# Attention kernel for one core: a step's weights are turned ahead of the first logits of the next pair of heads

## The chip, the core and the metric

The kernel runs on one core of a Trainium2 chip. The core has TensorE (PE in the rows: matmuls and transposes, which are matmuls against an identity), VectorE (DVE), ScalarE (ACT), GpSimd (POOL) and SyncE (SP, which here only issues DMAs). The metric is the device time of one launch in microseconds, as the median of several runs; a smaller number is better.

## The reference

Two layers are computed on a sequence of 1024 rows of width 1024 in float32. Each layer is attention followed by a mixture of experts:

```
u = rmsnorm(x);  proj = u @ w_in           # columns for four mixers A, B, C, D of 4 heads of width 64
A: causal attention from low-rank latents, with a rotary part
B: three dilated windows, merged by their softmax denominators, ALiBi
C: causal attention, logits += running sum of log sigmoid(forget gate)
D: sliding window of 128, grouped keys, ALiBi, a sink logit per head in the denominator only
h = x + [A | B | C | D] @ w_o
y = h + experts(rmsnorm(h))                # top group, then the top 2 of 8 experts in it
```

For each head an attention is: logits q.k, plus a bias from a table, the maximum of a row, the exponential, the sum of the exponentials as denominator, and the weights times the values. The kernel does this in blocks of 128 queries. Its weights come out with queries in the partitions, and the product with the values needs keys there, so each 128x128 block of weights is turned on TensorE.

## The kernel before, in words

A layer is a projection, the attention (function `attend`), and the routing with the experts. The change is in the attention, in the program of TensorE.

The attention goes over eight pairs of heads: pairs 0 and 1 belong to mixer B, 2 and 3 to A, 4 and 5 to C (the forgetting one), 6 and 7 to D (the window). A pair is cut into steps (`plan_steps`). Pairs 0 to 5 have six steps, k = 0 to 5, with query blocks 0 and 1, 2 and 3, then 4, 5, 6 and 7 alone. A causal block sees all blocks up to its own, so for both heads together step 3 has 12 blocks of weights, step 4 has 14 and step 5 has 16, while step 0 has only 6. Pairs 6 and 7 have four steps of 8 blocks at most. That makes 44 steps a layer.

The engines take turns on a step:

- TensorE, `logits` (L1423): the products of queries and keys, into banks 0 to 3. `AHEAD = 2`: the logits of step i + 2 are made in TensorE's turn i. They wait until VectorE has read the logits of step i + 1 (`logits_biased`), and the first step of a pair also waits until VectorE has moved the last quarter of that pair's turned queries and keys out of its bank (`heads_out`, L1596).
- VectorE, `bias_and_max` (L1642, and L1607 with L1616 for the forgetting mixer, L1649 for the sink floor of the window): adds the bias and takes the maximum. It writes the biased logits to `weights`.
- ScalarE, `exponentials` (L1536).
- TensorE, `transpose_weights` (L1434): turns the weights in groups of at most four blocks, a bank for each group.
- ScalarE (even groups, L1544) and VectorE (odd groups, L1658), `weights_out`: copy the turned groups out of their banks.
- TensorE, `values` (L1453): the products with the values, one step later, for step i - 1.

In steps 0 to 3 of a pair TensorE also turns a quarter of the next pair's queries and keys (`transpose_heads`, L1372 and L1376), and VectorE moves it out (L1596).

The turned groups, the turned heads and the turned denominators share three banks in a ring (`RING = 3`). The order of the ring is fixed by `plan_ring`: an entry takes the bank of the entry three places ahead of it, and TensorE waits until that one has been copied out (`ring_emptied_scalar` or `ring_emptied_vector`). Around step 4 of a pair the ring holds, in a row: the three groups of step 3 (ScalarE, VectorE, ScalarE), the last heads (VectorE), the four groups of step 4. So the first group of step 4 waits for the second group of step 3, the second group for the third group of step 3 by ScalarE, the third for the heads by VectorE, the fourth for the first group of step 4 by ScalarE.

Each engine runs its own program in the order in which it is written. ScalarE's order in a turn is: the first group of this step, the exponentials of the step two ahead, the third group of this step:

```
            for n in range(0, len(st.groups), 2):
                weights_out(st, n)
                if n == 0 and st.i + AHEAD < len(steps):
                    exponentials(steps[st.i + AHEAD])
```

VectorE's order in a turn is `bias_and_max` for the step two ahead, then the odd groups of this step, then the heads. GpSimd multiplies finished heads by their inverted denominators (L1316) when a DMA has spread these, and adds tables of the forgetting mixer (L1496).

## Time and profile before

| | us |
|---|---|
| median of 3 runs | 1819.93 (1818.78 to 1822.55) |
| the profiled execution | 1819.68 |
| its span, first to last instruction | 1817.7 |
| TensorE busy | 1717.8 (95%) |
| VectorE busy | 903.6 (50%) |
| ScalarE busy | 508.9 (28%) |
| attention's turning of weights, L1434, 984 matmuls | 131.2 busy |
| attention's products with the values, L1453, 1968 matmuls | 126.6 busy |
| attention's logits, L1423, 704 matmuls | 130.3 busy |

The busy times are sums over the span of one execution. The time of an execution is 1.98 us longer than its span. In the timelines further down, a run of matmuls of one line is merged to one row with its count, and a row's end reaches a little over the start of the next, as TensorE's matmuls are pipelined and their ends modelled; what a part of the program takes is read from start to start.

### The profile page before, as it was taken

Reading aid. Unit: us, or ns where it says so; the run is one execution under the profiler, and the core shown is the slowest. Engines: PE = TensorE matmul, PEld = TensorE weight load, DVE = VectorE, ACT = ScalarE, POOL = GpSimd, SP = SyncE. Lnnn points to the kernel's source line nnn. Section 1 sums busy time; section 2 is a strip of 40 time slices with the busy share of each in tenths; the row PEclk is TensorE's granted clock in tenths of the full one; section 3 lists DMA queues with packets and bytes.
Section 4 is the critical chain, followed back from the end, with each engine's and each line's share of the span. In section 5 each row is a group of like instructions: output and inputs, shape, how many; then the busy total and the mean of one; then the engine's idle time right before and its main releaser. Section 6 shows DMA issues by size and latency. Waiting matters only on the chain. (4 is left out here: it accounts for less than half of the span.)

```text
span 1817.7 us, 28939 instructions
## 1 busy us (share of the span) xinstructions
PE 1717.8 (95%) x10796; PEld 929.8 (51%) x10796; DVE 903.6 (50%) x2249; ACT 508.9 (28%) x1276; POOL 339.2 (19%) x336
## 2 busy tenths in 40 slices
PE   8999999999899899999999999999999998999991
PEld 4555556767555433333455555576675554333331
DVE  3645446667757522121386463556666663222124
ACT  2122026666422211111121210566663131111110
POOL 0036611020100111111101563111101001111110
PEclk9999999999999999999999999999999999999996
DMA  8010100203351699999673001002036238999998
GB/s 358 1 70 1 58 1 19 60 19 123 117 224 67 233 412 423 423 421 412 279 270 122 12 24 35 7 14 65 30 112 244 87 125 324 411 424 425 420 391 324
DMA packets 83097, 344.75 MB, mean 190 GB/s; under 512 B 14801, under 2 KB 24977, under 8 KB 58385
## 3 DMA queue, kind: packets, MB, share of 16 engines
q1 hardware_dynamic: 67120, 294.11, 40.8%
q0 software_dynamic: 11520, 33.57, 4.6%
q10 hardware_dynamic: 4320, 15.23, 2.2%
q8 instruction: 88, 1.44, 0.3%
q14 instruction: 49, 0.39, 0.1%
HBM read 313.34 MB, written 37.91 MB: 193 GB/s over the span
## 5 line engine op out<-in xcount | busy, mean ns | idle before, releaser
L599 PE MATMUL banks<-r_win,r_tile 128*128 128x384 f32 (+1 forms) x704 | 245.9, 497 | 0.0
L2355 PE MATMUL banks<-r_win,r_proj 128*32 128x512 f32 (+1 forms) x1104 | 199.6, 599 | 9.5 <-DMA extra<-in_w 3.6
L1536 ACT ACTIVATE r_win<-r_win 128x256 f32<-128x256 f32 (+7 forms) x256 | 177.9, 697 | 34.6 <-DVE r_win L1616 19.5
L599 PEld LDWEIGHTS banks<-r_win,r_tile 128*128 128x128 f32 x704 | 132.5, 190 | 97.3 <-issue 32.6
L2851 DVE SCALAR_TENSOR_TENSOR r_proj<-banks,rs,r_proj 128x256 f32<-128x256 f32 x40 | 19.4, 484 | 287.8 <-ACT r_proj L2476 287.8
L2355 PE MATMUL banks<-r_proj 128*32 128x512 f32 (+1 forms) x608 | 155.4, 594 | 0.0
L1423 PE MATMUL banks<-r_win 64*128 64x512 f32 (+3 forms) x704 | 130.3, 488 | 17.8 <-DVE r_win L1596 11.9
L599 PE MATMUL banks<-r_win,r_proj 128*128 128x384 f32 (+1 forms) x384 | 135.7, 496 | 0.0
L1434 PE MATMUL banks<-fixed,r_win 128*128 128x128 f32 x984 | 131.2, 279 | 2.5 <-ACT r_win L1544 2.4
L1434 PEld LDWEIGHTS banks<-fixed,r_win 128*128 128x128 f32 x984 | 105.1, 140 | 46.7 <-issue 36.3
L1453 PE MATMUL banks<-r_win,r_proj 128*64 128x128 f32 x1968 | 126.6, 277 | 0.0
L1544 ACT ACTIVATE r_win<-banks 128x512 f32<-128x512 f32 (+1 forms) x148 | 84.4, 572 | 117.4 <-PE banks L1434 117.4
L881 DVE SCALAR_TENSOR_TENSOR r_proj<-banks,rxs,extra 128x384 f32<-128x384 f32 (+3 forms) x100 | 56.4, 578 | 119.1 <-PE banks L599 119.1
L1453 PEld LDWEIGHTS banks<-r_win,r_proj 128*64 128x64 f32 x1968 | 105.7, 137 | 14.6 <-issue 12.8
L2355 PEld LDWEIGHTS banks<-r_win,r_proj 128*32 128x32 f32 (+1 forms) x1104 | 54.5, 113 | 113.5 <-issue 106.9
L689 ACT ACTIVATE extra<-banks,rxs 128x384 f32<-128x384 f32 (+1 forms) x44 | 23.7, 591 | 307.0 <-PE banks L599 277.8
L2370 PE MATMUL banks<-r_win,r_proj 128*32 128x512 f32 (+1 forms) x552 | 101.7, 595 | 0.7 <-ACT r_proj L2481 0.7
L2355 PE MATMUL banks<-extra,r_proj 128*32 128x512 f32 x288 | 100.5, 600 | 0.0
L599 PEld LDWEIGHTS banks<-r_win,r_proj 128*128 128x128 f32 x384 | 72.4, 190 | 53.4 <-issue 16.8
L2476 ACT ACTIVATE r_proj<-banks,rs 128x256 f32<-128x256 f32 x40 | 19.0, 476 | 281.6 <-PE banks L2355 281.6
L881 DVE SCALAR_TENSOR_TENSOR extra<-banks,rxs,extra 128x384 f32<-128x384 f32 (+1 forms) x88 | 53.5, 629 | 79.9 <-PE banks L599 79.7
L2098 POOL DMA_INDIRECT r_proj<-residual,rs x40 | 40.8, 1020 | 280.2 <-PE banks L2339 221.5
(297 smaller groups left out, 2832.6 us busy)
## 6 DMA issues: line engine op xcount, KB each, us to landing
r_win<-in_w SPq DMA_DIRECT2D x87, 1024.0 KB
r_proj<-in_w SPq DMA_DIRECT2D x54, 1024.0 KB
r_tile<-in_w SPq DMA_DIRECT2D x35, 1024.0 KB
extra<-in_w SPq DMA_DIRECT2D x16, 1024.0 KB
r_win<-in_w_in_quarters SPq DMA_DIRECT2D x16, 768.0 KB, 9.1
r_proj<-in_w_o SPq DMA_DIRECT2D x2, 4096.0 KB, 14.3
residual<-r_tile ACTq DMA_DIRECT2D x16, 512.0 KB, 4.7
r_proj<-expert_rows SPq DMA_DIRECT2D x8, 1024.0 KB, 13.5
```

What stands on the lines that cost most here:

```text
L599: mm = pe.matmul(bk[bank_of(G, n)][:, 0:COLS[ph]], rows[:, k, :], w[ph][name][:, k, :], start=(k == 0), stop=(k == HK - 1))
L689: return nc.scalar.activation(out, bk[bank][:, a:b], ACT.Copy, scale=s.rxs[:, t, 2:3])
L881: done = v.scalar_tensor_tensor(out=out, in0=bk[bank_of(G, product)][:, a:b], scalar=s.rxs[:, t, 2:3], in1=kept[row][:, a:b], op0=ALU.mult ...
L1423: mm = pe.matmul(bk[2 * it.j + it.bank + c // 512][:, 0:cw], qT[x][rows, qb * P:(qb + 1) * P], kT[x][rows, at + c:at + c + cw], start=True ...
L1434: mm = pe.transpose(bank[:, b * P:(b + 1) * P], weights[st.slot][:, (at + b) * P:(at + b + 1) * P], s.ident[:, :])
L1453: mm = pe.matmul(O[HD * it.j:HD * (it.j + 1), qb % HALF * P:(qb % HALF + 1) * P], pm[st.m][:, it.kb0 + b, v0:v0 + HD], pT[st.i % 2][:, (it ...
L1536: nc.scalar.activation(p, p, ACT.Exp, bias=top, scale=-1.0, accum_out=den[:, x, it.j, it.qb:it.qb + 1]).then_inc(g.ex.sem, 1)
L1544: nc.scalar.activation(pT[st.i % 2][:, at * P:(at + count) * P], ring_bank("w", (st.i, n))[:, 0:count * P], ACT.Copy).then_inc(g.ra.sem, 1)
L2098: nc.gpsimd.indirect_dma_start(out=xg[n % 2], out_offset=None, in_=s.h_dram, in_offset=bass.IndirectOffsetOnAxis(ap=slot_rows[:, col:col + ...
L2355: mm = pe.matmul(bk[2 + j][at, 0:2 * F].rearrange("p (c n) -> p c n", c=2), xT[j][:, k, at], w13[c][:, :, k, :], start=(k == 0), stop=(k = ...
L2370: mm = pe.matmul(bk[6 + b][at, :], hidT[j][:, k, at], w2[c][:, k, 512 * b:512 * b + 512], start=(k == 0), stop=(k == F // P - 1))
L2851: v.scalar_tensor_tensor(out=hid[j], in0=bk[2 + j][:, F:2 * F], scalar=slot_gates[:, col:col + 1], in1=sil[j], op0=ALU.mult, op1=ALU.mult) ...
```

## The change

TensorE's program makes the logits of the step two ahead and turns the weights of the present step. Before, the logits came first (but for the very first step of a layer). Now, where the step two ahead is the first of a pair, the weights of the present step are turned first and the logits come behind them. With six steps to a pair this is so in step 4 of pairs 0 to 5 and in step 2 of pair 6: seven places a layer, fourteen in all. They are called the first to the seventh place from here on; the first is where pair 1 begins, the seventh where pair 7 begins. Nothing is added or removed, and the programs of the other engines are the same as before.

```
--- before.py
+++ after.py
@@ -1469,12 +1469,14 @@
         s.last_product(3)
         logits(steps[1])
         for st in steps:
-            if 0 < st.i and st.i + AHEAD < len(steps):
-                logits(steps[st.i + AHEAD])
+            after = steps[st.i + AHEAD] if st.i + AHEAD < len(steps) else None
+            weights_first = after is not None and (st.i == 0 or after.k == 0)
+            if after is not None and not weights_first:
+                logits(after)
             for n in range(len(st.groups)):
                 transpose_weights(st, n)
-            if st.i == 0:
-                logits(steps[AHEAD])
+            if weights_first:
+                logits(after)
             if st.i > 0:
                 values(steps[st.i - 1])
             for pair, q in heads_at(st):
```

TensorE at the second place, before: the last heads have been turned just ahead of these rows, the logits (L1423) are those of pair 2's first step, the turned weights (L1434) those of pair 1's step 4, and L1453 the values of its step 3.

```order
L1423 MATMUL banks<-r_win 128x128 [waits logits_biased,ring_emptied_vector]
L1423 MATMUL banks<-r_win 128x128
L1423 MATMUL banks<-r_win 128x256 x2
L1434 MATMUL banks<-fixed,r_win 128x128 [waits ring_emptied_vector,weights_ready]
L1434 MATMUL banks<-fixed,r_win 128x128 x3
L1434 MATMUL banks<-fixed,r_win 128x128 [waits ring_emptied_scalar,weights_ready]
L1434 MATMUL banks<-fixed,r_win 128x128 x3
L1434 MATMUL banks<-fixed,r_win 128x128 [waits ring_emptied_vector,weights_ready]
L1434 MATMUL banks<-fixed,r_win 128x128 x3
L1434 MATMUL banks<-fixed,r_win 128x128 [waits ring_emptied_scalar,weights_ready]
L1434 MATMUL banks<-fixed,r_win 128x128
L1453 MATMUL banks<-r_win,r_proj 64x128 [waits ring_emptied_vector,ring_emptied_scalar]
```

The same place on TensorE after the change:

```order
L1434 MATMUL banks<-fixed,r_win 128x128 [waits ring_emptied_vector,weights_ready]
L1434 MATMUL banks<-fixed,r_win 128x128 x3
L1434 MATMUL banks<-fixed,r_win 128x128 [waits ring_emptied_scalar,weights_ready]
L1434 MATMUL banks<-fixed,r_win 128x128 x3
L1434 MATMUL banks<-fixed,r_win 128x128 [waits ring_emptied_vector,weights_ready]
L1434 MATMUL banks<-fixed,r_win 128x128 x3
L1434 MATMUL banks<-fixed,r_win 128x128 [waits ring_emptied_scalar,weights_ready]
L1434 MATMUL banks<-fixed,r_win 128x128
L1423 MATMUL banks<-r_win 128x128 [waits logits_biased,ring_emptied_vector]
L1423 MATMUL banks<-r_win 128x128
L1423 MATMUL banks<-r_win 128x256 x2
L1453 MATMUL banks<-r_win,r_proj 64x128 [waits ring_emptied_vector,ring_emptied_scalar]
```

The four logits, with their wait for `ring_emptied_vector`, have moved behind the fourteen turned blocks, whose four groups keep their own waits. At the seventh place there are two groups of four blocks, and both move ahead of the logits.

ScalarE at the same place, which is alike before and after: the third group of step 3 (the second row with L1544 here) stands behind the exponentials of step 5 (L1536 of 1024 columns), the first group of step 4 follows it, and then the exponentials of pair 2's first step.

```order
L1544 ACTIVATE r_win<-banks 128x512 [waits values_summed,ring_filled]
L1536 ACTIVATE r_win<-r_win 128x1024 [waits logits_biased] x2
L1544 ACTIVATE r_win<-banks 128x512 [waits ring_filled]
L1544 ACTIVATE r_win<-banks 128x512 [waits values_summed,ring_filled]
L1536 ACTIVATE r_win<-r_win 128x128 [waits logits_biased] x2
L1536 ACTIVATE r_win<-r_win 128x256 [waits logits_biased] x2
L1544 ACTIVATE r_win<-banks 128x512 [waits ring_filled]
```

Nothing has moved on this engine; its second row with L1544 is the copy for which the second group of step 4 waits.

## Rows read from the trace of the kernel before

**Rows 1.** TensorE and others over the first layer's attention (us, busy us, count; granted clock; DMA).

```profile
257.00:483.00 226.00, 211.38 (x2032) 152.63 (x2030) 148.87 (x447) 147.52 (x378) 35.01 (x25) 1.00 0.15 49
```

**Rows 2.** TensorE's waits in the same stretch: us in total, times, longest.

```profile
PE banks L1423 <- DVE r_win L1596: 5.9, 7, 0.9
```

**Rows 3.** Timeline at the second place: start, duration, engine, line, operation, count, [idle].

```profile
318.31 0.66 PE L1372 MATMUL banks<-fixed,r_proj 128*128 128x128 f32 x4
...
319.00 0.75 DVE L1596 TENSOR_SCALAR r_win<-banks,gain_qk 128x512 f32<-128x512 f32 x1 [0.30 <-PE banks L1372]
...
319.29 0.58 ACT L1544 ACTIVATE r_win<-banks 128x512 f32<-128x512 f32 x1
...
319.81 0.93 PE L1423 MATMUL banks<-r_win 64*128 64x128 f32 x8 [0.84 <-DVE r_win L1596]
...
320.67 1.84 PE L1434 MATMUL banks<-fixed,r_win 128*128 128x128 f32 x14
...
320.88 0.29 DVE L1642 CUSTOM_DVE_ANT_0 r_win<-banks,extra 128x128 f32<-128x128 f32 x1 [1.12 <-PE banks L1423]
...
321.65 0.42 DVE L1642 CUSTOM_DVE_ANT_0 r_win<-banks,extra 128x256 f32<-128x256 f32 x1
...
322.44 1.53 PE L1453 MATMUL banks<-r_win,r_proj 128*64 128x128 f32 x24
...
323.90 1.34 PE L1423 MATMUL banks<-r_win 64*128 64x384 f32 x6
```

**Rows 4.** Timeline at the first place.

```profile
288.06 1.06 ACT L1544 ACTIVATE r_win<-banks 128x512 f32<-128x512 f32 x2
...
288.78 1.28 PE L1434 MATMUL banks<-fixed,r_win 128*128 128x128 f32 x10 [1.19 <-ACT r_win L1544]
...
289.99 1.53 PE L1453 MATMUL banks<-r_win,r_proj 128*64 128x128 f32 x24
```

**Rows 5.** Timeline at the fifth place.

```profile
412.22 0.58 ACT L1544 ACTIVATE r_win<-banks 128x512 f32<-128x512 f32 x1
...
412.56 0.29 DVE L1607 CUSTOM_DVE_ANT_0 r_win<-banks,r_proj 128x128 f32<-128x128 f32 x1 [1.12 <-issue]
...
413.80 0.35 DVE L1616 CUSTOM_DVE_ANT_0 r_win<-banks,r_proj,r_win 128x128 f32<-128x128 f32 x1
...
414.15 1.53 PE L1453 MATMUL banks<-r_win,r_proj 128*64 128x128 f32 x24
...
415.61 0.59 PE L1423 MATMUL banks<-r_win 64*128 64x384 f32 x2
```

**Rows 6.** Timeline at the sixth place.

```profile
443.60 0.57 ACT L1544 ACTIVATE r_win<-banks 128x512 f32<-128x512 f32 x1
...
444.23 0.29 DVE L1642 CUSTOM_DVE_ANT_0 r_win<-banks,r_win 128x128 f32<-128x128 f32 x1 [1.12 <-PE banks L1423]
...
445.49 1.28 POOL L1316 TENSOR_TENSOR r_tile<-r_tile,r_win 128x512 f32<-128x512 f32 x1 [12.78 <-DMA r_win<-denominators]
...
445.66 1.12 DVE L1649 SCALAR_TENSOR_TENSOR r_win<-early_tab,r_win 128x2 f32<-128x2 f32 x1
...
445.79 1.53 PE L1453 MATMUL banks<-r_win,r_proj 128*64 128x128 f32 x24
...
446.82 0.51 ACT L1536 ACTIVATE r_win<-r_win 128x256 f32<-128x256 f32 x1 [0.74 <-DVE r_win L1649]
...
447.25 1.13 PE L1423 MATMUL banks<-r_win 64*128 64x256 f32 x8
...
448.32 0.87 PE L1434 MATMUL banks<-fixed,r_win 128*128 128x128 f32 x6
```

**Rows 7.** Timeline at the seventh place.

```profile
460.78 1.62 DVE L1596 TENSOR_SCALAR r_win<-banks,gain_qk 128x512 f32<-128x512 f32 x2 [0.24 <-PE banks L1376]
...
465.58 0.27 PE L1402 MATMUL banks<-fixed,r_win 128*8 128x128 f32 x1 [0.16 <-DVE r_win L1673]
```

**Rows 8.** The floor instruction of line 1649: shortest, median, longest ns.

```profile
L1649 DVE SCALAR_TENSOR_TENSOR r_win<-early_tab,r_win x32: 162/164/1269, 444.8 to 1370.8; 128x2 f32<-128x2 f32 x32
```

## The prediction

> **What bounds the kernel now.** I read first the table of stretches for the first layer's attention: TensorE is busy for 211.38 of 226 us, far longer than VectorE (148.87) or ScalarE (147.52) [rows 1]. So the attention is TensorE's own program plus the gaps in it, and a gap that goes is worth its length, if nothing else is late just behind it. The granted clock there is 1.00, which is the level of 2.4 GHz, so no stretch of it runs at half speed. Second, the list of TensorE's waits: its logits wait for VectorE's moving of the heads (L1596) seven times, 5.9 us in all, 0.84 each [rows 2]. These seven are the seven places of the change. The second layer has the same seven, so the change aims at 11.8 us. Third, the timelines at the places, to see what would be late next.
>
> At the second place [rows 3] the last heads are turned at 318.31 for 0.66 us, VectorE moves them out from 319.00 to 319.75, and the logits start at 319.81, 0.06 after. TensorE stands still for 0.84 us, with a row of weights behind the logits that is ready. The distances, from start to start, are: logits 0.86 (319.81 to 320.67), fourteen turned blocks 1.77 (to 322.44), values 1.46 (to 323.90), and then the next logits. The reader should look at a fourth row too: ScalarE's copy at 319.29, which ends at 319.87. It empties the bank for the second group of the weights of step 4.
>
> **The change part by part.** No instruction is added or taken away, and no DMA is moved. What moves is four logits per place, behind 14 turned blocks (8 at the seventh). I take each place by itself, as the difference in the start of the next piece of TensorE's work that no longer waits. Three delays are used. From VectorE's end to TensorE: 0.06 (319.75 to 319.81). From TensorE's end to VectorE: 0.14 (the logits end at 320.74, VectorE starts at 320.88). From ScalarE's end to TensorE: 0.14, from the first place, where the first of two copies ends 0.58 after 288.06, at 288.64, and TensorE goes on at 288.78 [rows 4].
>
> *Second and third place.* Turning starts as soon as the heads are turned, but only the first group of four blocks (about 0.5) gets through: the second waits for ScalarE's copy, 319.87 + 0.14 = 320.01. From there ten blocks take 1.21 (288.78 to 289.99 [rows 4]), to 321.22, and the logits 0.86, so the values start at 322.08 instead of 322.44: 0.36 gained, of 0.84. The third group waits for VectorE's move of the heads, ended at 319.75, and costs nothing. Next is the wait of the logits behind the values, which need VectorE to be through with the moved logits. VectorE took from 320.88 to 321.65 + 0.42 = 322.07, that is 1.19. Now the logits end at 322.15, VectorE starts at 322.29, is through at 323.48, and TensorE may go on at 323.54. The values end at 322.08 + 1.46 = 323.54. It is a tie; the 0.36 stands. The third place repeats the second to 0.01 us. Bounds: a gain of 0.84, none.
>
> *First place.* Here ScalarE is late for another reason, and the trace of before already shows the wait: TensorE stood still for 1.19 us ahead of the second group, until ScalarE's copy [rows 4]. That wait ends at 288.78 in either order. Before, the logits lay ahead of it and were hidden in it; now they come after the ten blocks. So the values start 0.86 later, a loss of 0.86, and both bounds are near it, since nothing that ScalarE waits for has moved.
>
> *The general rule of a place.* Before, the values start 0.86 + 1.77 = 2.63 after the start of the logits. Now they start 1.21 + 0.86 = 2.07 after ScalarE's copy reaches TensorE. The swap gains when that copy ends less than 0.42 us after the old start of the logits, and loses else. At the second place it ends 0.06 after.
>
> *Fifth place.* Pair 4's forgetting bias makes VectorE slower (two instructions for a row of blocks), so ScalarE's exponentials of step 5 and its copy behind them are late: the copy ends at 412.22 + 0.58 = 412.80 [rows 5]. The second group starts at 412.94, the values at 415.01 instead of 414.15: 0.86 lost. Then VectorE: from 412.56 to 413.80 + 0.35 = 414.15 it takes 1.59 for this mixer's first step. The moved logits end at 415.08, VectorE runs from 415.22 to 416.81, TensorE may make the next logits at 416.87. The values end at 416.47, so a new wait of 0.40 opens, and the next logits start at 416.87 instead of 415.61. The loss is 1.26. Bounds: 0.86 if VectorE's work overlaps better, 1.26.
>
> *Fourth place.* TensorE's and ScalarE's times are those of the second, so the values start 0.36 earlier, but the new pair is the first of the forgetting mixer and VectorE takes 1.59, not 1.19. In the second place's numbers: VectorE is through at 322.29 + 1.59 = 323.88, the next logits at 323.94 instead of 323.90 [rows 3, 5]. That is a loss of 0.04: the gain is eaten up. Bounds: a gain of 0.36, a loss of 0.04.
>
> *Sixth place.* ScalarE's copy ends at 444.17 [rows 6]; second group at 444.31, values at 446.38 instead of 445.79, 0.59 lost. VectorE's first step of the window took from 444.23 to just ahead of 445.66, some 1.40. Now the logits end at 446.45, VectorE runs from 446.59 to 447.99, the next logits start at 448.05 instead of 447.25: 0.80 lost. One more is late here. The third group of step 4 lies behind the new pair's exponentials on ScalarE, and those wait for VectorE's second floor (L1649). In before they start at 446.82, and with the copy behind them (two of 0.50, one of 0.57) they take 1.57. Now the floor ends at 447.99 + 0.17 (its median is 0.164 [rows 8]), ScalarE starts at 448.20, its copy ends at 449.77 and reaches TensorE at 449.91. Step 5's second group would start at 448.05 + 1.07 + 0.50 = 449.62 and waits for it. Before, it started at 448.32 + 0.50 = 448.82. The loss is 1.09. Bounds: 0.59 and 2.04, the latter if the floor instruction keeps its long time.
>
> That long time: L1649 took 1.12 us at 445.66 instead of 0.16, and ended when GpSimd's multiply, 445.49 to 446.77, did [rows 6]. I take 0.17 for the moved one, as it now falls behind GpSimd's multiply, which nothing has moved. The Trainium skill says on its page "SBUF — State Buffer", in "Who interferes with whom", that a VectorE instruction with two SBUF inputs shares a port with a GpSimd instruction that reads SBUF, and that whichever starts second is blocked until the first is done; the trace agrees, with an end 0.01 us after GpSimd's. By that rule the sum below stands; without it, with 1.12 as the price of the instruction wherever it falls, it would be 1.9 us more.
>
> *Seventh place.* Two groups only, and VectorE moves two quarters of heads, 460.78 to 462.40, so the logits started at 462.46 [rows 7]. The eight turned blocks fill the gap nearly exactly. But TensorE's next wait but one is for the inverted denominators at 465.58, which VectorE makes behind the bias of the moved logits, and TensorE was already waiting 0.16 for it. The logits do not start earlier than 462.46, so neither does that; what TensorE gains ahead of it, it waits there. I take nothing gained, and 0.09 lost, for the logits that now begin when the eight blocks are done. Bounds: nothing, 0.09.
>
> *Sum.* A layer: + 0.86 - 0.36 - 0.36 + 0.04 + 1.26 + 1.09 + 0.09 = 2.62 us, and 5.24 us for two, as the second layer's waits are the same. Behind the attention all engines meet before the experts, and every load of expert weights is issued after that, so I let the delay pass to the end in full. The profiled execution took 1819.68 (span 1817.7 and 1.98 around it), which gives 1824.9. It lies 0.25 below the median shown; against the median of 1819.93 it is 1825.2, 0.29% slower.
>
> **The rivals.**
>
> *The copy by ScalarE does not hold the second group.* Then the whole turning fits the gap. At the second place all fourteen blocks would follow the heads (turned by about 318.9) and the values would start at 318.9 + 1.77 + 0.86 = 321.5, the gap of 0.84 gained. That holds for four places (first, second, third, sixth); VectorE's 1.59 leaves about half of it at the fourth and the fifth, the seventh gives none: 4 x 0.84 + 2 x 0.4 = 4.2 a layer, 8.3 for two, 1811.6. It decides from the point where ScalarE's copies end some 0.4 to 1.4 us earlier than they do. Against it: the 1.19 us for which TensorE waits for just that copy at the first place [rows 4], and the bank's order in the ring. For it: only one of the seven places shows the wait, in the others the logits hid it.
>
> *The losses are taken up later.* In before TensorE waits for other engines at several points of a layer. If the losing places' delays met a wait that ends at a fixed time, as at the seventh place, the sum would fall to about nothing: 1820. For it: the gains of two places and the losses of three are of one size. Against it: each wait in the attention hangs on TensorE's own earlier work, so it moves along.
>
> *The floor instruction stays long*, or the new wait of the fifth place comes at the fourth and the third too: 1827.1.
>
> **How the numbers follow.** A measurement of this kernel can tell about 0.2%, 3.6 us, from no change. The forecast at 1825.2 has 0.68, with a range of its own from 1822.3 (each place at its lower loss but for the gains as worked out) to 1827.1. The absorbed case has 0.13, the free copy 0.10, the long floor 0.05, and 0.04 are left for what I have not seen, on both sides. Slower by over 0.2%: nearly all of the forecast and the long floor, 0.71. Within 0.2%: the absorbed case and the low end of the forecast, 0.17. Faster: 0.12. The range from 1820.5 to 1827.5 holds the forecast, the long floor and a part of the absorbed case.
>
> **What would show it.** In the profile of the changed kernel, TensorE's wait for L1596 ahead of the logits is gone from the first six places, and in its stead there is a wait ahead of L1434's second group, released by ScalarE's L1544. The turning can start some 0.9 ahead of the old start of the logits and its first group takes 0.5, so this wait is about 0.6 at the second to fourth place (from 319.4 to 320.01), 1.9 at the fifth, 1.6 at the sixth and 3.1 at the first. The logits behind the values wait for VectorE for 0.4 at the fifth place, none at the second. L1649 has lost its long instance at the sixth place. From the second to the third place's values the distance is as before; from the start of the attention to the end of the fifth place it has grown. Wrong would be: no wait of L1434 for ScalarE at the second place (then the first rival), or an attention that is 2.6 us longer and a total that is not.

## The result, and where the time went

The changed kernel takes 1829.78 us, the median of six runs (1826.71 to 1833.45), against 1819.36 for the kernel before, timed beside it (six runs, 1818.4 to 1823.83). The ratio is 1.0053, with a 95% interval from 1.0041 to 1.0065: 9.6 us slower, with 7.5 to 11.8 as its interval. The forecast was 5.2 us slower. Its direction came, its size did not, and the time lies above the range. The profiled execution of the changed kernel took 1828.85 us, 9.17 more than that of before, so what its trace shows is of the size that is asked for.

Lines of the attention from 1472 on stand two further down in the changed kernel: L1544 is L1546 now, L1596 is L1598, L1642 is L1644, L1607 and L1616 are L1609 and L1618, L1649 is L1651, L1658 is L1660, L1667 is L1669, L1673 is L1675. The page of the changed kernel (busy us, share, count; then the granted clock in 40 slices; then a group: busy, mean ns, idle ahead of it with what ended most of it):

```profile
PE 1724.4 (94%) x10796; PEld 935.4 (51%) x10796; DVE 902.0 (49%) x2249; ACT 509.6 (28%) x1276; POOL 338.7 (19%) x336
...
PEclk9999999999999899999999999999999998999996
...
L1434 PE MATMUL banks<-fixed,r_win 128*128 128x128 f32 x984 | 133.0, 280 | 16.0 <-ACT r_win L1546 15.3
```

TensorE is 6.6 us longer busy, though it does the same instructions: a part of them ran at a lower clock. The row of the clock has an 8 in its 14th and in its 34th slice (594 to 639 and 1507 to 1553 us), where the routing is, and 9 all through the attention. In the kernel before it has a 9 in both of these slices, but the page of the fastest kernel below has the same two 8s, so they do not go with the loss. A slice is 45.7 us long, and a fall of a few microseconds does not show in its tenth, so this row must not be read as "the attention is undisturbed" (see below). And the turning of weights (L1434) waits 15.3 us for ScalarE in the two layers. TensorE's waits in the first layer's attention, from 255 to 488 us (us in all, times, longest), say the same:

```profile
PE banks L1434 <- ACT r_win L1546: 7.7, 7, 3.1
PE banks L1402 <- DVE r_win L1675: 3.1, 3, 1.6
PE banks L1423 <- DVE r_win L1644: 2.7, 2, 1.6
...
PE banks L1423 <- DVE r_win L1618: 1.0, 2, 0.7
...
PE banks L1385 <- DVE r_win L1660: 0.5, 1, 0.5
```

The seven waits for the heads, 5.9 us in all [rows 2], are gone, and the waits for ScalarE's copy have grown from 1.2 us (the one of the first place [rows 4]) to 7.7. The wait of L1402 was 2.1 us before; the 1.0 more is that of the seventh place, where the prediction expected it. The last two rows are of waits behind the moved logits, for VectorE. The one of L1385 stands in no step of the prediction.

The second place in the changed kernel (timeline: start, duration, engine, line, operation, count, [idle before]):

```profile
320.12 0.66 PE L1372 MATMUL banks<-fixed,r_proj 128*128 128x128 f32 x4
320.66 0.63 PE L1434 MATMUL banks<-fixed,r_win 128*128 128x128 f32 x4
...
321.10 1.07 ACT L1546 ACTIVATE r_win<-banks 128x512 f32<-128x512 f32 x2
...
321.82 1.28 PE L1434 MATMUL banks<-fixed,r_win 128*128 128x128 f32 x10 [0.53 <-ACT r_win L1546]
323.03 0.93 PE L1423 MATMUL banks<-r_win 64*128 64x128 f32 x8
323.89 1.31 PE L1453 MATMUL banks<-r_win,r_proj 128*64 128x128 f32 x20
```

One group of four blocks goes ahead, the second waits for ScalarE, ten blocks and the logits follow. All of this is as forecast. The last heads start 1.81 later than in before (320.12 against 318.31 [rows 3]), the values 1.45 later (323.89 against 322.44): 0.36 gained at this place.

In the same way each place is read as the growth of the distance between the two traces at its end. In the profiled execution (us):

| place | forecast | layer 1 | layer 2 |
|---|---|---|---|
| first | +0.86 | +1.47 | +3.68 |
| second | -0.36 | -0.36 | -0.36 |
| third | -0.36 | -0.36 | -0.36 |
| fourth | +0.04 | +0.40 | +0.05 |
| fifth | +1.26 | +1.26 | +1.26 |
| sixth | +1.09 | +1.06 | +1.41 |
| seventh | +0.09 | +0.10 | +0.10 |
| after the seventh | none | none | +1.08 |
| sum | +2.62 | +3.57 | +6.86 |

The layers together lose 10.43 instead of 5.24. Ahead of the first layer's attention the trace is 0.34 late already, between the two attentions it gets 2.14 back, and behind the second it loses 0.6 more. The sum of these is 9.2. So this total agrees with the median's 9.6 in part by chance, as the 2.14 do not come again in a second profile (below).

**The first place, first layer.** From 287 to 294 us:

```profile
289.12 1.28 PE L1434 MATMUL banks<-fixed,r_win 128*128 128x128 f32 x10 [3.11 <-ACT r_win L1546]
290.34 0.93 PE L1423 MATMUL banks<-r_win 64*128 64x128 f32 x8
...
291.19 1.53 PE L1453 MATMUL banks<-r_win,r_proj 128*64 128x128 f32 x24
...
292.52 1.02 DVE L1660 COPY r_win<-banks 128x512 f32<-128x512 f32 x2
...
293.26 0.41 PE L1385 MATMUL banks<-fox,fixed 128*128 128x32 f32 x2 [0.54 <-DVE r_win L1660]
```

The values start 0.86 later, as forecast: 1.20 (291.19 less 289.99 [rows 4]) less the 0.34 that was there. But the next piece of TensorE's program here is not logits. It is the sums of the forget gates (L1385), which go through the ring too, and their bank is emptied by VectorE's copy of a group of turned weights. In VectorE's program that copy stands behind the bias of the moved logits, so it now starts at 292.52. In the kernel before it started at 289.45 and nobody waited for it:

```profile
289.45 1.08 DVE L1658 COPY r_win<-banks 128x512 f32<-128x512 f32 x2 [1.10 <-PE banks L1434]
...
291.45 0.41 PE L1385 MATMUL banks<-fox,fixed 128*128 128x32 f32 x2
```

The forget sums start 1.81 later, 1.47 of it made here. That is 0.61 more than was forecast.

**The first place, second layer.** The granted clock fell. The same six microseconds in the changed kernel and in the kernel before (stretch; busy us of TensorE, weight load, VectorE, ScalarE, GpSimd; granted clock; DMA):

```profile
1186.00:1192.00 6.00, 6.00 (x40) 5.02 (x41) 2.06 (x10) 1.91 (x9) 3.02 (x3) 0.51 0.01 3
```

```profile
1186.00:1192.00 6.00, 6.00 (x54) 4.68 (x51) 1.74 (x6) 1.63 (x5) 1.25 (x2) 1.00 0.00 0
```

TensorE is busy for all six microseconds in both, but at 0.51, the level of 1.2 GHz, where before it was 1.00, the level of 2.4. The rows of the changed kernel at that place:

```profile
1185.85 2.37 PE L1434 MATMUL banks<-fixed,r_win 128*128 128x128 f32 x10 [3.11 <-ACT r_win L1546]
...
1188.14 1.65 PE L1423 MATMUL banks<-r_win 64*128 64x128 f32 x8
1189.73 2.55 PE L1453 MATMUL banks<-r_win,r_proj 128*64 128x128 f32 x24
```

Behind a standstill of 3.11 us the ten blocks take 2.29 from start to start instead of 1.22 in the first layer, the logits 1.59 instead of 0.85, the values 2.48 instead of 2.07. These three are 2.2 us longer, with the wait for the ring (0.61 in the first layer) hidden in the slow values. The same standstill stands in the first layer, and there the clock stayed at 1.00.

**Behind the seventh place, second layer.**

```profile
1374.66 1.26 POOL L1316 TENSOR_TENSOR r_tile<-r_tile,r_proj 128x512 f32<-128x512 f32 x1 [8.44 <-DMA r_proj<-denominators]
1374.70 1.25 DVE L1669 TENSOR_TENSOR r_win<-r_win 128x8 f32<-128x8 f32 x1
...
1376.33 0.27 PE L1402 MATMUL banks<-fixed,r_win 128*8 128x128 f32 x1 [1.62 <-DVE r_win L1675]
```

An instruction of VectorE on eight columns, 0.17 us elsewhere, took 1.25 and ended when GpSimd's multiply did. TensorE waited 1.62 for what follows it. In the kernel before, VectorE's had started 0.10 ahead of GpSimd's, not 0.04 behind it, and TensorE waited 0.54:

```profile
1367.15 0.17 DVE L1667 TENSOR_TENSOR r_win<-r_win 128x8 f32<-128x8 f32 x1
1367.25 1.27 POOL L1316 TENSOR_TENSOR r_tile<-r_tile,r_proj 128x512 f32<-128x512 f32 x1 [7.88 <-DMA r_proj<-denominators]
...
1367.70 0.27 PE L1402 MATMUL banks<-fixed,r_win 128*8 128x128 f32 x1 [0.54 <-DVE r_win L1673]
```

This is the rule of the Trainium skill ("SBUF — State Buffer", "Who interferes with whom") that the prediction cited for the floor instruction of the sixth place; the 1.25 us here agree with it. The prediction asked only whether the one meeting that it saw would go, not where a new one would come.

**Behind the seventh place, first layer.** The table has "none" here, but the place is not quiet. The kernel before had a meeting of the same kind there, the longest instance of the floor instruction (the 1269 ns of [rows 8]), and TensorE waited behind it:

```profile
471.76 1.26 POOL L1316 TENSOR_TENSOR r_tile<-r_tile,r_proj 128x512 f32<-128x512 f32 x1 [8.31 <-DMA r_proj<-denominators]
471.77 1.27 DVE L1649 SCALAR_TENSOR_TENSOR r_win<-early_tab,r_win 128x2 f32<-128x2 f32 x1
...
473.50 0.27 PE L1402 MATMUL banks<-fixed,r_win 128*8 128x128 f32 x1 [1.64 <-DVE r_win L1673]
```

In the profiled execution of the changed kernel they met again (1.24 us at 475.68). In a second profile of it they did not, and 1.10 us came back:

```profile
476.29 0.17 DVE L1651 SCALAR_TENSOR_TENSOR r_win<-early_tab,r_win 128x2 f32<-128x2 f32 x1
...
476.92 0.27 PE L1402 MATMUL banks<-fixed,r_win 128*8 128x128 f32 x1 [0.54 <-DVE r_win L1675]
```

### The profile page after: what moved, and what is told of

The parts are those of the page before. It is cut to its first block and busy times, and to the rows that moved or that the text cites. A ratio compares the mean times of both kernels' runs of the same rounds, so it can differ in the third digit from the quotient of the medians.

```text
span 1826.9 us, 28939 instructions
## 1 busy us (share of the span) xinstructions
PE 1724.4 (94%) x10796; PEld 935.4 (51%) x10796; DVE 902.0 (49%) x2249; ACT 509.6 (28%) x1276; POOL 338.7 (19%) x336
## 3 DMA queue, kind: packets, MB, share of 16 engines
q8 instruction: 88, 1.44, 0.3%
## 5 line engine op out<-in xcount | busy, mean ns | idle before, releaser
L1434 PE MATMUL banks<-fixed,r_win 128*128 128x128 f32 x984 | 133.0, 280 | 16.0 <-ACT r_win L1546 15.3
L1423 PE MATMUL banks<-r_win 64*128 64x512 f32 (+3 forms) x704 | 131.1, 490 | 8.2 <-DVE r_win L1644 5.8
L1434 PEld LDWEIGHTS banks<-fixed,r_win 128*128 128x128 f32 x984 | 106.1, 141 | 58.4 <-issue 28.7
L1453 PE MATMUL banks<-r_win,r_proj 128*64 128x128 f32 x1968 | 127.6, 279 | 0.0
L1453 PEld LDWEIGHTS banks<-r_win,r_proj 128*64 128x64 f32 x1968 | 106.7, 138 | 17.2 <-issue 15.4
L1546 ACT ACTIVATE r_win<-banks 128x512 f32<-128x512 f32 (+1 forms) x148 | 83.3, 571 | 92.6 <-PE banks L1434 92.6
L1644 DVE CUSTOM_DVE_ANT_0 r_win<-banks,r_win 128x256 f32<-128x256 f32 (+7 forms) x128 | 68.7, 579 | 50.3 <-PE banks L1423 50.1
```

Of the source, the lines that this page charges most:

```text
L1423: mm = pe.matmul(bk[2 * it.j + it.bank + c // 512][:, 0:cw], qT[x][rows, qb * P:(qb + 1) * P], kT[x][rows, at + c:at + c + cw], start=True ...
L1434: mm = pe.transpose(bank[:, b * P:(b + 1) * P], weights[st.slot][:, (at + b) * P:(at + b + 1) * P], s.ident[:, :])
L1453: mm = pe.matmul(O[HD * it.j:HD * (it.j + 1), qb % HALF * P:(qb % HALF + 1) * P], pm[st.m][:, it.kb0 + b, v0:v0 + HD], pT[st.i % 2][:, (it ...
L1546: nc.scalar.activation(pT[st.i % 2][:, at * P:(at + count) * P], ring_bank("w", (st.i, n))[:, 0:count * P], ACT.Copy).then_inc(g.ra.sem, 1)
L1644: nc.vector.tensor_tensor_reduce(out=weights[st.slot][:, it.at * P:(it.at + it.nb) * P], in0=s.bank_pairs[it.j][:, at:at + it.nk], in1=tab ...
```

## The experiments

Twelve kernels were run, in three groups; one of them is the changed kernel once more. In each group the kernel before ran beside them; its medians were 1819.89, 1820.18 and 1820.31. A gain or loss in us is the ratio's distance from 1 times 1820. The edits are shown as cuts against the changed kernel, and where only a `weights_first` line with + stands, it replaces the same line as in the first edit. The longer edits move the lines of the attention down by a few more: the floor instruction is L1652 and the move of the heads L1602 in rows below.

### The first place by itself, and the other six

```
-            weights_first = after is not None and (st.i == 0 or after.k == 0)
+            weights_first = after is not None and (st.i == 0 or after.k == 0 and after.pair == 1)
```

> The new order at the first place of each layer alone (where pair 1 begins), the old one at the other six. Theory 1 (the places' own losses, and a clock that falls): 0.86 us for the logits that now follow ScalarE's late copy, 0.61 for the forget sums behind, whose bank VectorE empties later, so 1.5 in each layer's attention; and some 2.2 more in a layer where TensorE's granted clock falls to 1.2 GHz behind the 3.1 us wait. Together 3 to 7 us of attention, the time 2 to 6 us above before. Theory 2 (the clock has no part in it, the difference beyond 5.2 us lies behind the attention): 1.5 a layer, and 1.0 as granted clock in the stretch behind the wait of both layers, in every profile.

Measured: 1825.67 (1820.77 to 1829.17), ratio 1.0027 [1.0014, 1.0039], 4.9 us slower, for a place that the prediction had at 2 x 0.86 = 1.7. Its profile shows the clock at the first place of either layer (here the first):

```profile
288.00:290.00 2.00, 1.60 (x12) 1.35 (x14) 0.00 (x0) 0.73 (x2) 2.00 (x3) 0.86 0.00 0
290.00:292.00 2.00, 2.00 (x15) 1.35 (x17) 0.48 (x5) 0.15 (x1) 1.57 (x2) 0.50 0.00 0
292.00:294.00 2.00, 2.00 (x25) 1.83 (x23) 1.65 (x8) 2.00 (x9) 0.00 (x0) 0.79 0.00 0
```

The distance to before grows by 2.4 us at the first place of each layer, and twice that is near the 4.9. (The profiled execution itself took 1821.34, well below the median, as 3.2 us came back between its two attentions.) Of the 2.4, 1.47 are what the wait and the ring cost at full clock, and some 0.95 is left for the clock.

```
+            weights_first = after is not None and (st.i == 0 or after.k == 0 and after.pair != 1)
```

> The new order at the six other places, the old one at the first. Theory 1: a layer's attention is longer by -0.36 -0.36 +0.04 (0.40 in the first layer) +1.26 +1.06 (1.4 in the second layer) +0.10, that is 1.7 to 2.2 us, and a further 1.1 in the second layer from a VectorE instruction that now meets GpSimd's multiply near the end; 4 to 5.5 us in both, the time 3 to 5 us above before, at clock 1.00 behind the first place, and the runs lie closer together than those of the change. Theory 2: about the whole 9 to 10 us of the change remains, as the first place has but 1.5 a layer in it.

Measured: 1825.32 (1823.98 to 1829.04), ratio 1.0030 [1.0020, 1.0040], 5.5 us slower; the prediction's terms for these six places give 3.5. The clock behind the first place stays at 1.00 in both layers, and the six places cost 2.04 and 2.03 in its profile. So about half of the loss is made by the one place, 4.9 of 9.6, and the two halves add up (10.4, inside 7.5 to 11.8).

### The places that gain

```
+            weights_first = after is not None and (st.i == 0 or after.k == 0 and after.pair in (2, 3))
```

> The new order at the second and the third place alone, where the ledger of places has a gain. Theory 1: 0.36 gained at each, 0.72 a layer, 1.4 in all: the time 0.5 to 1.5 us below before, at the edge of what five rounds tell, but plain in the timeline. Rival (moving logits behind the turned weights costs as such, by its order on TensorE): no gain or a loss at these two places too.

Measured: 1819.11 (1814.94 to 1821.58), ratio 0.9992 [0.9983, 1.0001], 1.5 us faster. The interval touches no change, so the time alone does not settle it. The profile does: the distance falls by 0.36 to 0.37 at each of the four places, and 4 x 0.36 is 1.44. The change is right at the second and the third place, by less than half of the 0.84 that the wait there seemed to offer.

### One layer only

```
+            weights_first = after is not None and (st.i == 0 or after.k == 0 and layer == 0)
```

> The new order in the first layer's attention alone. Its attention is 3.6 us longer in the profile of the change. Theory A (the delay passes on in full, as the prediction had it): the time is 3.6 us above before or more, the same as with the second layer alone. Theory B (the expert stage of the first layer, where TensorE waits for weight loads, takes up a part): in the profile of the change only 1.8 of 3.9 us were left where the second layer's projection runs, so 1 to 3 us above before, and less than with the second layer alone.

Measured: 1824.71 (1821.05 to 1827.74), ratio 1.0021 [1.0010, 1.0032], 3.8 us slower.

```
+            weights_first = after is not None and (st.i == 0 or after.k == 0 and layer == 1)
```

> The new order in the second layer's attention alone. Its attention is 5 to 7 us longer: places 4.0, VectorE's meeting with GpSimd 1.1, and up to 2 where the granted clock falls at the first place. Theory A: 5 us or more above before, or as much as the first layer's alone. Theory B: 5 to 7 us above before and clearly more than the first layer's alone, as less lies behind it to take the delay up.

Measured: 1825.12 (1822.19 to 1827.52), ratio 1.0028 [1.0018, 1.0039], 5.1 us slower. The two add up to 8.9, close to the whole change's 9.6. A delay of the first layer is passed on: in the profile of the first kernel the distance is 4.27 at the seventh place, 3.17 behind it, where the meeting of the kernel before is gone, and 3.8 where the second layer begins. The 2.14 us that the changed kernel got back between the attentions were therefore an accident of that execution; a second profile of it (below) gets nothing back. Even the kernel with the change in the second layer alone, whose program up to there is that of before, comes 2.7 us earlier to its second attention than the trace of before. So single executions differ by microseconds between the attentions, and what the change costs has to be read at the places and from the medians.

The first of the two shows one thing more. In its second layer the order is the old one, and the clock fell there as well:

```profile
1184.00:1186.00 2.00, 1.16 (x11) 0.60 (x9) 1.29 (x4) 1.99 (x4) 0.24 (x1) 1.00 0.05 19
1186.00:1188.00 2.00, 0.82 (x7) 0.60 (x6) 1.20 (x8) 2.00 (x5) 2.00 (x3) 0.90 0.00 0
1188.00:1190.00 2.00, 2.00 (x10) 1.82 (x10) 0.69 (x1) 2.00 (x10) 2.00 (x3) 0.50 0.03 8
```

TensorE had been busy for 1.98 of the four microseconds ahead of it (1.16 and 0.82). The place is a thin one in either order: TensorE has gaps there. What the change does there is to make one standstill of 3.1 us out of two shorter ones. In the layer that has the new order the clock fell in both kernels, behind a first place that cost 2.5 us in the one and 3.1 in the other. The row of the kernel with the change in the second layer alone:

```profile
1182.00:1184.00 2.00, 2.00 (x12) 1.67 (x12) 0.00 (x0) 0.00 (x0) 2.00 (x3) 0.50 0.00 0
```

### Is it the standstill that lowers the clock?

The change, with matmuls put into the wait of the first place, whose results nobody reads:

```
                 transpose_weights(st, n)
+                if n == 0 and after is not None and after.k == 0 and after.pair == 1:
+                    pe.wait_ge(g.mx.sem, g.mx.at(layer, items_to(after.i - 1)))
+                    keep_busy(pe, s, bk[0], 5)
```

> The changed kernel with five idle matmuls of 512 columns more at the first place, between the first and the second group of turned weights, where TensorE waits 3.1 us for ScalarE's copy; their product is written to a bank of logits that is free then and is overwritten. Theory 1: the wait shrinks to some 0.6 us, the granted clock behind it stays at 1.00 in both layers, the 0.86 + 0.61 of that place stay, and the second layer's attention is about 2.2 us shorter than with the change; the time is 1.5 to 3 us below that of the change and its runs scatter less. Theory 2: no difference to the change.

Measured: 1828.91 (1828.14 to 1831.62), ratio 1.0045 [1.0031, 1.0059], 8.2 us slower, hardly less than the change. The expectation that the clock stays missed:

```profile
292.00:294.00 2.00, 1.46 (x21) 1.22 (x17) 1.51 (x6) 2.00 (x9) 0.00 (x0) 1.00 0.00 0
294.00:296.00 2.00, 2.00 (x15) 1.64 (x16) 0.19 (x1) 0.06 (x1) 0.00 (x0) 0.91 0.00 0
```

It was at 1.00 until 294 us and fell in the two microseconds from there (0.50 in the next two), behind the wait of 0.54 for the ring and the small matmuls of the forget sums. The filler was also too long: it took 4.46 us and held the second group up by 1.0 in each layer, so the time alone does not show what filling the wait is worth. A standstill of 3.1 us is not needed for the clock to fall.

With three matmuls instead of five:

> The changed kernel with three idle matmuls of 512 columns at the first place, between the first and the second group of turned weights; five of them took 4.46 us and overran the wait of 3.1 us, so three, some 2.7 us, should fit. Theory 1 (the granted clock falls because TensorE stands still there): the first place is no later than with the change, the clock stays at 1.00 behind it, and the time is 1 to 3 us below the change. Theory 3 (it falls for what follows as well, the wait and the small matmuls of the forget sums): the clock still falls in one layer or both, some us later, and the time is that of the change.

Measured: 1826.46 (1821.63 to 1832.4), ratio 1.0038 [1.0025, 1.0051], 6.9 us slower. In its profile the filler holds nothing up, the clock is 1.00 throughout the first layer's place, and in the second layer it falls later and for less (0.54 and 0.61 in the four microseconds from 1190). The unchanged changed kernel ran beside it:

> The changed kernel as it is, once more, for a second profile of it and for a time beside the others. The shifts of the places in TensorE's timeline should repeat to some 0.05 us; the granted clock behind the first place, if it is a matter of how the waits fall in time and not of the layer, should fall in another layer than the second alone, or in both. Time 8 to 11 us above before.

Measured: 1830.04 (1826.5 to 1832.02), ratio 1.0050 [1.0036, 1.0064], 9.1 us slower; the first result is repeated. The filler's 2.2 us less are of the size that the clock costs in the traces, but the intervals overlap (4.6 to 9.3 and 6.6 to 11.6), so the medians only point that way. The second profile of the change is of more use. The clock fell at the first place in both layers, not in one: the place cost 2.5 in the first layer and 3.7 in the second. All other places repeated the table to 0.05 us, the odd ones too: +0.40 at the fourth in the first layer, +1.45 at the sixth in the second. Behind the seventh place L1402 lost its 1.0 again in the second layer, and in the first it gained 1.10, as the meeting of the kernel before was gone. The two layers lost 3.4 and 6.8 in all. Nothing was got back between the attentions: the distance was 3.4 behind the first, 4.0 in the experts and 4.6 where the second begins.

### The copy that the second group waits for

If ScalarE's late copy holds the turning, it helps to let it go first. In ScalarE's program, in step 3 of pairs 0 to 5, both copies ahead of the exponentials:

```
+            copy_first = not st.window and st.k == 3
             for n in range(0, len(st.groups), 2):
                 weights_out(st, n)
-                if n == 0 and st.i + AHEAD < len(steps):
+                if n == (2 if copy_first else 0) and st.i + AHEAD < len(steps):
                     exponentials(steps[st.i + AHEAD])
```

With the change:

> The changed kernel, but ScalarE copies the third group of step 3 out before the exponentials of step 5, not behind them, in the six pairs of six steps. Theory (the second group's bank, held until ScalarE's late copy, decides the sign of a place): with that copy early the waits of L1434's second group at the second to sixth place are gone; what is left is a short wait of the fourth group. Per layer: first place +0.9, second and third -0.5 each, fourth -0.1, fifth +0.3, sixth +0.1, seventh +0.1, about +0.4, and 0 to 2 more if the clock falls at the first place, where the wait moves to the fourth group. The time is 1 to 4 us above before and 6 us or more below the change. Rival (the loss is in VectorE's later start on the moved logits, whatever the bank): the fifth and sixth place keep their 1.26 and 1.1.

Measured: 1825.04 (1821.23 to 1833.67), ratio 1.0032 [1.0018, 1.0046], 5.8 us slower, so better than the change by 3.8 and worse than the kernel before. The mechanism is shown: the waits ahead of the second group are gone, and the second and third place gain 0.58 each, the fifth costs 0.38 instead of 1.26. By that the expectation's rival, a loss by VectorE's later start alone, falls for the fifth place: 0.86 of its 1.26 were the bank's. Three things kept it slow. At the first place the standstill moved on to the fourth group (2.46 us) and the clock fell in both layers, in the second to 0.50 from 1186 to 1198, the longest fall behind the first place of any profile; the place cost 2.0 in the first layer and 6.5 in the second. (This profiled execution took 1831.07, 6 us above the kernel's median, so it is not a typical one.) At the fourth place of the first layer VectorE's longer bias and its late start take 0.76 back behind a gain of 0.58; in the second layer, where it starts on time, 0.41. And the sixth cost 1.0 (1.3 in the second layer), where the expectation had next to nothing:

```profile
447.46 1.27 POOL L1316 TENSOR_TENSOR r_tile<-r_tile,r_win 128x512 f32<-128x512 f32 x1 [13.04 <-DMA r_win<-denominators]
447.77 0.98 DVE L1652 SCALAR_TENSOR_TENSOR r_win<-early_tab,r_win 128x2 f32<-128x2 f32 x1
...
449.49 1.14 PE L1423 MATMUL banks<-r_win 64*128 64x256 f32 x8 [0.95 <-DVE r_win L1645]
```

The moved floor instruction met GpSimd's multiply again, took 0.98 us instead of 0.16, and TensorE waited 0.95 behind it. In the change the first floor instruction started at 449.88, behind a multiply that had begun at 448.22; here VectorE is 2.1 us earlier and GpSimd 0.8, and they meet.

Without the change:

> TensorE's order as before, ScalarE's early copy alone. By the rows of before only the first place waits for that copy, 1.19 us ahead of the second group; now the fourth group waits there for the first group's copy, so the values start 0.4 to 0.5 earlier: 0.9 us in two layers, the time 0 to 2 us below before, hardly to be told from it. Rival: it gives the larger part of the 5 to 7 us of the run with both.

Measured: 1818.97 (1815.43 to 1824.61), ratio 0.9992 [0.9981, 1.0004]: 1.5 us faster, or nothing. In its profile the first place gains 0.40 in each layer, and the others move by 0.12 at most.

### Only as much turning as fills the wait

The first group fits in the wait for the heads without any copy. So one group ahead of the logits, the others behind them:

```
-            weights_first = after is not None and (st.i == 0 or after.k == 0)
-            if after is not None and not weights_first:
+            weights_first = after is not None and st.i == 0
+            one_group_first = after is not None and st.i > 0 and after.k == 0
+            if after is not None and not weights_first and not one_group_first:
                 logits(after)
             for n in range(len(st.groups)):
                 transpose_weights(st, n)
+                if n == 0 and one_group_first:
+                    logits(after)
```

> One group of four turned blocks ahead of the moved logits, the others behind, with ScalarE in its old order. By the rows of before: second to fourth place -0.53 each, sixth -0.27, the fifth and the first nothing, as TensorE waits for ScalarE's copy there in any order: 1.9 us a layer, 3.7 in all, the time 2.5 to 4.5 us below before and 2 to 3 us above the same with the early copy. Rival (the early copy alone made the gain of the earlier run): no gain here.

Measured: 1817.51 (1814.24 to 1819.32), ratio 0.9983 [0.9973, 0.9994], 3.1 us faster than the kernel before. The second, third and fourth place gain 0.53 each. At the first TensorE still waits 1.77 for ScalarE's copy; in the first layer nothing changes by it, in the second the clock fell to 0.50 and 1.6 were lost. At the fifth the logits cover the time until ScalarE's copy only in part (ten blocks wait 0.52 for it), and nothing is gained.

With ScalarE's copies ahead of the exponentials as well:

> At each place one group of four turned blocks ahead of the logits, the others behind them, and ScalarE's early copy as in the run before. By the rows of before the one group fills 0.5 of the 0.84 us gap, the logits start when they did, so VectorE and ScalarE lose nothing, and the other groups find their banks free: second to fourth place -0.53 each, fifth -0.55, sixth -0.3 to -0.5, first -0.45, seventh 0: 2.9 us a layer, 5.8 in all, the time 4 to 6 us below before. Rival (any matmul of transposes ahead of the logits delays them): no gain, or a loss.

Measured: 1813.93 (1810.84 to 1816.88), ratio 0.9962 [0.9949, 0.9974], 6.9 us faster (4.7 to 9.3) than the kernel before, and the fastest of all. Its second place:

```profile
317.93 0.66 PE L1372 MATMUL banks<-fixed,r_proj 128*128 128x128 f32 x4
...
318.47 0.63 PE L1434 MATMUL banks<-fixed,r_win 128*128 128x128 f32 x4
...
319.43 0.93 PE L1423 MATMUL banks<-r_win 64*128 64x128 f32 x8 [0.33 <-DVE r_win L1602]
...
320.29 1.31 PE L1434 MATMUL banks<-fixed,r_win 128*128 128x128 f32 x10
```

The logits stand where the heads allow them, 0.06 after VectorE; of the 0.84 us of idle time, 0.33 is left, and the values come at 321.52, 3.59 after the heads (317.93) instead of 4.13 [rows 3]. The second to fourth place gain 0.53, the fifth 0.57, the first 0.40. At the sixth the values start 0.53 earlier too, but behind them a part is taken back, and 0.23 is left in the first layer and 0.41 in the second. Its longest wait for ScalarE is 1.24, at the first place, and behind that the clock stays at 1.00 in both layers. The two edits by themselves gave 3.1 and 1.5. What the profile of the kernel with both has over their sum is the fifth place's gain, which neither has alone, and it lacks the fall of the clock that the order of one group has by itself.

## Why the prediction was right and where it failed

**What held.** The wait for L1596 went, and a wait of L1434's second group for ScalarE came. Its length is 0.53 at the second place (about 0.6 forecast) and 3.11 at the first (3.1); at the fifth and the sixth it is 1.39, where 1.9 and 1.6 were forecast. It ended where it was said to, so the losses there came out all the same. The terms of the second, third, fifth and seventh place were met within 0.01 us in both layers, the sixth within 0.03 in the first layer. At the fifth the values came later and the new wait behind them opened, 0.34 where 0.40 was worked out. The floor instruction at the sixth place got back to 0.16. The first rival (the copy does not hold the second group) fell with the second place's rows. The rival that losses are taken up later fell with the kernels that have the change in one layer only. The direction is therefore no luck: it rests on the fifth and the sixth place, whose terms were met.

**The first place: two terms were missing.** The step says "Before, the logits lay ahead of it and were hidden in it; now they come after the ten blocks. So the values start 0.86 later, a loss of 0.86, and both bounds are near it". The values do start 0.86 later. But at the other places the step went on to what is waited for behind the values, and here it stopped at them. The forget sums take a bank of the ring that VectorE empties behind the moved logits' bias: 0.61 in the first layer, shown by TensorE's own row. The bounds were wrong for the same reason. The reason given there, that nothing which ScalarE waits for has moved, says nothing of VectorE's copies.

**The granted clock.** The prediction took the 1.00 of the attention [rows 1] as given for both orders. It forecast a wait of 3.1 us at the first place and did not ask what that does to the clock. In five profiles some layer has the new order at this place: two of the changed kernel, one with this place alone, and those with one layer only. There the clock fell in seven of eight instances, for three to seven microseconds, at a price of about 1 to 2.2 us each (2.2 in the first profile, 1.0 and 2.2 in the second, 0.95 twice with the place alone, 1.0 and 1.6 with one layer only). With the old order on both engines it fell in one of eight: not in the kernel before, in the one with the six other places or in the one with two places, and once in those with one layer only, where it cost 1.5. So the new order makes the fall much more frequent, and in the profiled execution this is the largest part missed, 2.2 us. That the standstill alone decides is not shown: with the standstill filled the clock fell later (in three of four instances), and behind a wait of 1.77 it fell in one of two. What can be said is that this stretch is thin in any order, and that the change makes it thinner. The Trainium skill ("TensorE: Matmul & The Clock Gate", "HAM oscillation — how this bites in real kernels") warns that a wait between two bursts of matmuls can bring TensorE back to its lower rate; the rows at 1186 us agree, and the first layer's 1.00 behind the same wait shows that it need not come. This should have made a rival of its own, with the matmuls behind the first place at half speed.

**Fourth place in the first layer, sixth in the second: a row of before was not read.** The fourth place was worked out "in the second place's numbers", and the second layer was taken as the first ("the second layer's waits are the same"). In the trace of before, VectorE's first bias of a pair at the fourth place of the first layer, at the fourth of the second, and at the sixth of the second reads:

```profile
381.94 0.29 DVE L1607 CUSTOM_DVE_ANT_0 r_win<-banks,r_win 128x128 f32<-128x128 f32 x1 [1.48 <-PE banks L1423]
...
1276.88 0.29 DVE L1607 CUSTOM_DVE_ANT_0 r_win<-banks,r_win 128x128 f32<-128x128 f32 x1 [1.12 <-PE banks L1423]
...
1339.88 0.29 DVE L1642 CUSTOM_DVE_ANT_0 r_win<-banks,r_win 128x128 f32<-128x128 f32 x1 [1.47 <-PE banks L1423]
```

VectorE idles 1.12 at the second, third, fifth and seventh place and at the sixth of the first layer [rows 3, 6]. At these two it idles 1.48 and 1.47: it starts some 0.5 after the logits' end, not 0.14. Nobody waited for it then. The changed kernel has the same two late starts:

```profile
384.44 0.29 DVE L1609 CUSTOM_DVE_ANT_0 r_win<-banks,r_win 128x128 f32<-128x128 f32 x1 [2.89 <-PE banks L1423]
...
1283.03 0.29 DVE L1609 CUSTOM_DVE_ANT_0 r_win<-banks,r_win 128x128 f32<-128x128 f32 x1 [2.54 <-PE banks L1423]
...
1348.29 0.29 DVE L1644 CUSTOM_DVE_ANT_0 r_win<-banks,r_win 128x128 f32<-128x128 f32 x1 [3.85 <-PE banks L1423]
```

2.89 is 0.35 more than at the same place of the second layer, and 3.85 is 0.36 more than the 3.49 at the sixth place of the first. Now TensorE's next logits wait for it, and the places cost 0.36 and 0.32 more than forecast. The trace of before had both rows, and the prediction's rule with 0.50 in place of 0.14 gives 0.40 at the fourth place, as measured. What holds VectorE for this third of a microsecond is not found; the profile names TensorE's logits as the releaser, and they had ended. It is the same two places in the kernel before, in both profiles of the changed kernel and in the fastest one.

**The meetings with GpSimd.** The long-floor rival (1.9 us) was about the instruction L1649. Its price, 0.95 a meeting, was near the 1.08 measured, and the place was wrong: L1669 behind the seventh place in the second layer. The step named one meeting that the change removes, and costed those that it may bring at nothing. It also left out one that was there: [rows 8] has an instance of 1269 ns, longer than the 1.12 that the step speaks of. It stood behind the seventh place of the first layer, where TensorE waited for it, and in the second profile its going gave 1.10 back.

**The sum.** The difference of 5.19 us in the profiled execution is: 0.61 for the ring in the first layer, 2.82 for ring and clock in the second, 0.36 and 0.01 at the fourth place, 0.32 less 0.03 at the sixth, 0.02 at the seventh, 1.08 for the meeting; all from the table. In that execution the errors have one sign. In the second profile one has the other: the 1.10 behind the seventh place came back, and the clock's 1.0 in the first layer made up for it. A range that ends 0.4 above the rival with the long floor left no room for terms that were costed at nothing.

**Open.** How often the clock falls at the first place, and what decides it; what makes VectorE start 0.35 late at two of fourteen places, in either order; what makes up the microseconds by which executions differ between the attentions, from 3.2 earlier than the trace of before to 1.2 later in the profiles here.

## What to carry to other kernels

A wait names one producer, but the work moved into it has waits of its own: it gains only as far as its first own wait, and here that was one group of four, worth 0.5 of 0.84 us. Move just so much (that and an earlier copy made 6.9 us faster what the whole move made 9.6 slower), and follow every engine that stands behind the moved piece until its next customer, not only until the first one that is on time. Where a move joins short waits into one long one, look at the granted clock behind it, and add a margin on the slow side.

## What the runs showed of the hardware

The granted clock can fall to 0.50 for some microseconds inside an attention that otherwise runs at 1.00. It did so behind a wait of TensorE of 3.1 us in seven of eight instances: the same order and the same wait of 3.11 us had it in one layer of an execution and not in the other. In one of eight it did so in the old order, behind two shorter waits. Three matmuls put into the wait put the fall off or kept it away; with five it came behind the next wait.

VectorE instructions on 2 or 8 columns, of 0.16 or 0.17 us, took 1.12, 0.98 and 1.25 us when they fell beside a GpSimd multiply of 1.27 that had started first, each ending with it. The one that started 0.10 ahead of the multiply took its 0.17; the one that started 0.04 behind took 1.25. So a shift of 0.14 us between two engines was worth 1.08 us to a third. The fourteen profiles have no exception: in 42 cases the multiply had started first and was still at work, and VectorE's instruction ended 0.02 to 0.03 after it; in 8 cases VectorE's had started 0.02 to 0.13 ahead, and it took its 0.16 or 0.17.
